# Twelve of 31 taps of one channel group of the long convolution as diagonal products on TensorE, and half a tile of the output product placed after the turns

**Trace summary.** The page is one execution under the profiler, slowest core; times in us unless marked ns, Lnnn a source line. Parts: engine busy times, 40 slices in busy tenths (PEclk is TensorE's granted clock), DMA queues, the critical chain, the costliest instruction groups (busy, mean ns, idle before and its releaser), DMA issues.

```text
span 1692.5 us, 21600 instructions
## 1 busy us (share of the span) xinstructions
PE 1450.2 (86%) x8337; PEld 1181.1 (70%) x8337; DVE 1108.4 (65%) x1361; ACT 703.9 (42%) x632; POOL 261.6 (15%) x331
## 2 busy tenths in 40 slices
PE   7999999869589999997999958998695999999950
PEld 5786798747477777774489946887374787777730
DVE  3436642436598888884569995614356788889926
ACT  4423123322377776771131213223213677777711
POOL 1110110001112221113200102200012122222216
PEclk9999999979799999998989987999796999999985
DMA  8610240562589999996653001603815699999962
GB/s 320 236 53 1 88 144 26 192 256 100 191 311 346 343 348 341 354 360 241 190 170 99 26 3 37 201 26 117 331 66 199 233 363 353 338 346 362 360 253 108
DMA packets 107121, 356.72 MB, mean 211 GB/s; under 512 B 12521, under 2 KB 42249, under 8 KB 90129
## 3 DMA queue, kind: packets, MB, share of 16 engines
q1 hardware_dynamic: 86784, 308.43, 50.5%
q0 software_dynamic: 16704, 43.44, 7.2%
q10 hardware_dynamic: 3553, 3.73, 0.7%
HBM read 343.33 MB, written 28.72 MB: 220 GB/s over the span
## 4 chain that ended last, share of the span: by engine, by line
PE 40%; DVE 25%; DMA 17%; issue 8%; ACT 6%; POOL 2%; DVEq 0%; SPq 0%; ACTq 0%; POOLq 0%
PE ps L610 15%; DMA raw<-in_w_gate_dram 12%; DVE wlo L1915 8%; PE ps L639 7%; ACT whi L1482 3%; PE ps L1181 3%; DVE xlo L1688 3%; PE ps L1057 3%; DVE wlo L1685 2%; PE ps L865 2%; PE ps L658 2%; DVE arena L2210 2%; PE ps L890 2%; PE ps L912 2%; DVE gb L2210 2%
## 5 line engine op out<-in xcount | busy, mean ns | idle before, releaser
L1915 DVE TENSOR_TENSOR wlo<-raw,whi 128x2048 fp32r<-128x2048 f32 x192 | 435.5, 2285 | 84.2 <-ACT whi L1482 83.8
L1482 ACT ACTIVATE whi<-raw 128x2048 fp32r<-128x2048 f32 x192 | 366.8, 1916 | 156.1 <-DMA raw<-in_w_down_dram 100.1
L1057 PE MATMUL ps<-whi,xhi 128*128 128x512 f32 x768 | 291.5, 407 | 33.7 <-issue 18.0
L1057 PE MATMUL ps<-wlo,xhi 128*128 128x512 f32 x768 | 284.3, 397 | 0.0
L1057 PE MATMUL ps<-whi,xlo 128*128 128x512 f32 x768 | 284.0, 397 | 0.0
L1057 PEld LDWEIGHTS ps<-whi,xhi 128*128 128x128 f32 x768 | 144.0, 191 | 71.1 <-issue 41.3
L1057 PEld LDWEIGHTS ps<-wlo,xhi 128*128 128x128 f32 x768 | 146.1, 190 | 34.6
L1057 PEld LDWEIGHTS ps<-whi,xlo 128*128 128x128 f32 x768 | 146.7, 191 | 32.9
L1688 DVE TENSOR_TENSOR xlo<-ps,xhi 128x1024 fp32r<-128x1024 f32 (+2 forms) x108 | 107.2, 994 | 71.5 <-ACT xhi L1312 34.0
L610 PE MATMUL ps<-whi,xhi 128*128 128x512 f32 (+1 forms) x400 | 133.0, 415 | 20.2 <-DVE wlo L1685 16.4
L1685 DVE TENSOR_TENSOR wlo<-raw,whi 128x2048 fp32r<-128x2048 f32 x48 | 108.8, 2286 | 57.8 <-ACT whi L1307 57.8
(11 more groups left out here) (329 smaller groups left out, 2089.9 us busy)
## 6 DMA issues: line engine op xcount, KB each, us to landing
raw<-in_w_gate_dram SPq DMA_DIRECT2D x66, 1024.0 KB, 8.5
raw<-in_w_up_dram SPq DMA_DIRECT2D x66, 1024.0 KB, 7.2
raw<-in_w_down_dram SPq DMA_DIRECT2D x64, 1024.0 KB, 7.2
raw<-in_cache_mem_k_dram SPq DMA_DIRECT2D x16, 1024.0 KB, 5.4
raw<-in_cache_mem_v_dram SPq DMA_DIRECT2D x16, 1024.0 KB, 5.7
raw<-in_w_k_dram SPq DMA_DIRECT2D x8, 1024.0 KB, 8.2
raw<-in_w_v_dram SPq DMA_DIRECT2D x8, 1024.0 KB, 10.3
raw<-in_w_q_dram SPq DMA_DIRECT2D x8, 1024.0 KB, 9.3
```

Source lines behind the costliest of these rows:

```text
L1057: mm = pe.matmul(ps[:, bank + half, :], x[:, k, :], w[s][:, at:at + 512], start=(k == 0 and n == 0), stop=(k == 2 * k_unit - 1 and n == 2))
L1482: act.activation(whi[s % RING][:, :], raw[r % RING][:, :], ACT.Copy).then_inc(sig("hi_made"), 1)
L1915: dve.tensor_tensor(wlo[s % RING][:, :], raw[r % RING][:, :], whi[s % RING][:, :].bitcast(F32), ALU.subtract).then_inc(sig("lo_made"), 1)
```

**Old kernel.**

| what | us |
|---|---|
| time, median of 3 runs (lowest, highest) | 1696.21 (1691.94, 1707.36) |
| the profiled execution's own time, and its span | 1694.33, span 1692.5 |
| PE, DVE, ACT busy over the span | 1450.2, 1108.4, 703.9 |
| one tap on DVE (L2210): median duration, 116 of them | 0.744 |
| last DVE operation of the projections ends; first tap of the last 28 begins | 985.3; 991.98 |
| ACT makes `xhi` of the short convolution (L1598): begins, lasts | 985.36, 2.02 |
| DVE makes `xlo` of it (L1688), right behind DVE work that ends at 987.5: begins, lasts | 987.45, 2.41 |
| four SiLU activations over 128x128 in a row on ACT (L1614) | 1.50 |
| PE idle from the end of the half product to the first turn (L1253) | 12.27 |

**Computes.**

```python
def mixer_cd(x, hist_c, hist_d, w_in, conv_c_w, conv_c_b, ln_c_g, ln_c_b, conv_d_w, w_out):
    h = jnp.einsum('ntd,de->nte', x, w_in)
    glu = h[..., :D_C] * jax.nn.sigmoid(h[..., D_C:2 * D_C])
    cc, new_hist_c = causal_dwconv(glu, hist_c, conv_c_w)          # 31 taps, 512 channels
    c_out = jax.nn.silu(layer_norm(cc + conv_c_b, ln_c_g, ln_c_b))
    ...
    cd, new_hist_d = causal_dwconv(gate_c * xt, hist_d, conv_d_w)  # 3 taps, 512 channels
    d_out = gate_b * cd
    y = jnp.einsum('nte,ed->ntd', jnp.concatenate([c_out, d_out], axis=-1), w_out)
    return y, new_hist_c, new_hist_d
```

**Change tried.** The last twelve taps (19 to 30) of channel group 3 leave DVE's list. ACT builds twelve 128x128 diagonal matrices, each the identity scaled by one tap's column of weights, in the unused first half of `xhi`; nine of them follow, three precede, the making of `xhi`'s second half (`d_hi`). TensorE multiplies each with the shifted input, plain fp32, 128x512, and sums them in PSUM bank 2. DVE adds that bank in one more 128x512 operation. The half product of tile 1 (24 matrix products, banks 2 and 3) moves from before the convolution's turns to after `conv_rows` of tiles 0 to 2.

```diff
+    share("hist1_tr", [("hist1_tr", 1), ("taps_mm", 1)])
+    share("glu_gate", [("glu_gate", 4), ("tap_diag", 12)])
...
+        xhi_at = nc.sbuf_base
         xhi = sb("xhi", [P, KC, TOK], F32R)
+        xhi_first = nc.alloc_sbuf_tensor_at("xhi_first", [P, G4 * TOK], F32, offset=xhi_at)
...
+        PE_TAPS = range(TAPS_C - 12, TAPS_C)
+        TAPS_BANK = 2
+        tap_diag = [xhi_first[:, n * P:(n + 1) * P] for n in range(len(PE_TAPS))]
...
+                for n, tap in enumerate(PE_TAPS):
+                    pe.wait_ge(sig("tap_diag"), past("tap_diag") + n + 1)
+                    mm = pe.matmul(ps[:, TAPS_BANK, 0:SEQ], tap_diag[n], gluT[:, G4 - 1, tap:tap + SEQ],
+                                   start=(n == 0), stop=(n == len(PE_TAPS) - 1))
+                mm.then_inc(sig("taps_mm"), 1)
+
+                def short_half(t):
+                    row_product("out1", t, rows(t), cols(t), t, "wout1", t == 0, False, SHORT_FIRST[:2])
+
                 pe.wait_ge(sig("d_hi"), 1)
                 pe.wait_ge(sig("d_lo"), 1)
-                for t in range(2):
-                    row_product("out1", t, rows(t), cols(t), t, "wout1", t == 0, False, SHORT_FIRST[:2])
+                short_half(0)
...
                 for t in range(3):
                     conv_rows(t)
+                short_half(1)
                 conv_columns(0)
                 conv_rows(3)
                 conv_columns(1)
...
                 act.wait_ge(sig("d_out"), 4)
-                act.activation(xhi[:, G4:KC, :], cd, ACT.Copy).then_inc(sig("d_hi"), 1)
+                for n, tap in enumerate(PE_TAPS):
+                    act.activation(tap_diag[n], ident[:, :], ACT.Copy, scale=ccol[:, G4 - 1, tap:tap + 1]).then_inc(sig("tap_diag"), 1)
+                    if n == 2:
+                        act.activation(xhi[:, G4:KC, :], cd, ACT.Copy).then_inc(sig("d_hi"), 1)
...
-                TAPS = [(g, k) for g in range(G4) for k in range(TAPS_C)]
+                TAPS = [(g, k) for g in range(G4) for k in range(TAPS_C) if g < G4 - 1 or k not in PE_TAPS]
...
-                        if k == TAPS_C - 1:
+                        if (g, k) == TAPS[-1]:
+                            dve.wait_ge(sig("dve_chain"), max(written.values()))
+                            link(dve.tensor_tensor(acc[:, g, 0:SEQ], acc[:, g, 0:SEQ], odd_taps[g % 2], ALU.add))
+                            dve.wait_ge(sig("taps_mm"), past("taps_mm") + 1)
+                            dve.tensor_tensor(acc[:, g, 0:SEQ], acc[:, g, 0:SEQ], ps[:, TAPS_BANK, 0:SEQ], ALU.add).then_inc(sig("conv"), 1)
+                        elif k == TAPS_C - 1:
```

**Effect.** The kernel needs nearly the same time, 0.38% less.

The kernel takes 1688.74 us after the change (median of 20 runs, 1683.25 to 1695.72) and 1694.88 us before it (median of 20 runs, 1684.04 to 1707.36). The ratio is 0.9962 with a 95% interval of 0.9946 to 0.9978: 6.4 us less, between 3.7 and 9.2. The forecast gain was 2.7 us, counted from the median of three runs, 1696.21 us. The direction held, the time lies inside the stated range by 0.24 us, and the gain was more than twice the forecast one.

What follows compares the result with a forecast made beforehand. The prediction took DVE's last taps and joining addition, then ACT's tail copies to the turns, as the bound. Terms 0.3 + 0.5 + 1.9 gave about 2.7 us of gain: 1693.5 us, range 1688.5 to 1699.

Steps and rivals of the forecast that it cites:

- DVE's saving: End of the convolution on DVE: twelve taps at a pitch of 0.66 us leave the path, 7.9 us.
- What is put back on DVE's path: DVE's path in the convolution: extra addition 0.7 us; three diagonals ahead of `d_hi` delay `xlo` by about 1.1 us.
- TensorE's tap products: TensorE ahead of the turns: taps cost 0.44 us each, 5.3 us in all, and fit into its idle time.
- PE comes out of idleness at 0.50: Moved half product ahead of `conv_columns(0)`: 24 products take 5.6 us at full clock; taken as 7 because PE starts at 0.50.
- That gives some 2 to 2.5 us more: From `conv_columns(0)` on: full clock halves that turn and brings the next 24 products from 7.51 to 5.6 us.
- The way to the other side: Moved half product stays at half clock, 10.3 us; following products keep 7.51 us; path 3 us longer, time 1699 us.

**Why the size of the prediction was wrong.**

**Main cause of the measured outcome.** DVE sets the end of the convolution, and its list became 6.4 us shorter: from the addition that ends group 2 to ACT's tail copies (DVE's part) it takes 24.40 us, not 30.79. All of that reaches the end, since the stretch behind it, up to the first turn of a normalised tile (TensorE's part), takes as long as before (29.85 and 29.71 us). It does so although 24 products were moved into it, because TensorE's clock stayed at 1.00 there. With the twelve taps left out of the kernel before, DVE's part was 7.95 us shorter and the kernel took 0.9927 of before (0.9905 to 0.9948). With the half product back in its old place the changed kernel took 0.9959 of before (0.9938 to 0.9979), beside 0.9962 for the change; with only the half product moved it took 1.0007 (0.9983 to 1.0031). So the taps off DVE are the cause, and the move is not. But with the move, the clock decides how much is kept: with one tap product on TensorE in place of twelve, DVE's part was just as short, TensorE's part took 32.51 us, and the kernel took 1.0001 of before (0.9975 to 1.0027).

**DVE's saving: right.** The prediction took twelve pitches of 0.66 us off, 7.9 us. With the twelve taps simply left out, DVE's part shrank by 7.95 us.

**What is put back on DVE's path: right, a little high.** It was to be 0.7 us for the second addition and 1.1 for three diagonals ahead of `d_hi`, the high part of the short convolution's result. Measured 0.73 for the addition, and 0.83 for the diagonals, which took 0.99 us on ACT: DVE's `xlo` begins 7.69 us behind the addition that ends group 2 (986.48 - 978.79), not 6.86 (987.45 - 980.59). 7.95 less these two is the 6.39 us; the prediction said 6.

**TensorE's tap products: wrong by a factor of two, and this is the step that failed.** The prediction took a timeline row of 15 matmuls in 6.60 us for 15 products of 0.44 us, twelve of which would take 5.3 us. That row counts MATMUL records, and here a plain fp32 product leaves two: the twelve tap products are counted as x24 and took 10.58 us, 0.88 each. The trace of before had it: line L1181 runs 64 products by the code, while the view of that one line counts 128:

```profile
L1181 PE MATMUL ps<-raw,arena x128: 592/592/697, 785.0 to 841.4; 128*128 128x512 f32 x128
```

The Trainium skill, page "FP8 and Floating Point Precision", section "TensorE Precision Notes", says that true fp32 takes four passes through the array. An estimate from that page is 4 x 512 columns at 2.4 GHz, 0.85 us, and the trace's 0.88 agrees.

**"PE comes out of idleness at 0.50": wrong, by the step before.** With 5.3 us less of tap products TensorE would have been idle for about 7.5 us ahead of the turns, an estimate from the 2.27 us measured. With 10.58 us it was idle for 2.27 us, and the clock stayed at 1.00, through the turns (1.50 us for twelve, not 2.79), the moved half product (5.54 us, not the 7 forecast) and the 24 products behind it. The first turn back to columns came 33.60 us behind the addition that ends group 2, 3.26 earlier than before (36.86), where the prediction had 0.3. That was shown by making the forecast state: with one tap product in place of twelve TensorE was idle for 7.98 us, the turns began at 0.50, and TensorE's part took 32.51 us, 2.80 more than before. The prediction had charged TensorE's part 3.3 (6.0 gained, 2.7 left), and it was 0.14. That is 3.2 of the 3.7 us by which the prediction fell short of the measured 6.4 us, taken from the addition that ends group 2 to the third `alpha*h` addition. Of the rest 0.4 is DVE's part, and 0.15 lies behind the first turn of a normalised tile.

**"That gives some 2 to 2.5 us more" behind the moved product: right in kind, a little low.** The prediction expected the clock to be full behind the moved product, so that the work there would run faster than before. The 24 products that follow took 5.78 us in place of 7.51, and two groups of four turns 0.45 and 0.63 us in place of 1.13 and 1.09; together 2.9 us. But this only pays for the move. The moved half product costs 3 us where TensorE comes out of 17.79 us of idle time at half clock (TensorE's part took 32.68 us against 29.71, in the kernel before with the move alone). In the changed kernel it costs 0.14 us net, which is nothing within the scatter: with the old order of work and the turns mostly at half clock, the same part took from 28.65 to 29.71 us in three kernels.

**The way to the other side** (half clock all through the moved product, 3 us slower) did not come about. Even with one tap product in place of twelve, and 7.98 us of idle time, the clock rose within the moved half product, which took 6.90 us, not 10.3.

The Trainium skill, page "TensorE: Matmul & The Clock Gate", section "Part 1: The HAM clock gate (the 'warmup' mystery)", states that the default state is the throttled one and that activity releases it. The traces agree: the turns ran at 0.50 (1.2 GHz) behind 3.29, 7.98, 12.27 and 17.79 us of idleness, and at 1.00 behind 2.27 and 0.59. Behind 4.28 us they began near 1.00, and the clock was 0.50 within 0.4 us of their start.

**What to carry to other kernels.**

Work that is moved to an idle engine is not only a cost to be hidden: on TensorE it can hold the clock, by shortening the gap that is left ahead of the work that others wait for. So its duration has to be sized as carefully as that of work on the path. Before a row is divided by its count, check by the code how many records one operation leaves. Judge a gain of a few microseconds in a span of 1.7 ms by a stretch between two fixed instructions, and split that stretch by the engine that is waited for: here one part gave 6.39 us and the other took back 0.14, while single runs of one kernel scattered by more than the whole gain (1684.04 to 1707.36 us before the change). Then ask how well each part repeats.

**What the runs showed that was not expected.**

These readings are from one profiled run of each kernel. Taking work off TensorE lengthened the path: with eleven of twelve tap products gone the stretch from DVE's addition that ends group 2 to the third `alpha*h` addition took 71.88 us, not 68.95. Adding work to the unchanged kernel, fifteen products that are thrown away, went with a stretch that was 2.3 us shorter (73.06 against 75.35). But nearly all of that lies in 24 and in 48 products (6.05 us against 7.51, 12.09 against 12.86) whose time also differs between kernels without such filling (6.48 to 7.51 us, and 11.49 to 12.98), and the whole time was 0.9996 of before (0.9978 to 1.0013), so no gain is shown. Twelve such products did nothing (75.24 us), since 3.29 us of idleness were left and the clock fell in them. With the twelve taps left out of the kernel before, the idle time was 4.28 us, and there the clock held until the turns had begun and then fell: the length of the idle time alone does not say which clock the next work meets.

In the old order of TensorE's work ScalarE sets a limit to what faster first turns can bring. The first SiLU starts 7.22 us after the tail copies begin before the change, 7.16 us with fifteen filling products and 7.18 us with the taps left out, because the issue of eleven small stores and a table load of 1.28 us stand ahead of it on that engine. In the changed kernel it starts after 9.68 us, behind the moved half product. Whether less issuing on ScalarE would bring the old order of TensorE's work ahead of the new one was not tried.
